# A sparse attention's keys are turned on GpSimd, and queries and keys are transposed inside v's product

## The edit

GpSimd turns the keys (`key_rope`, behind its table copies), and VectorE no longer does. TensorE transposes the queries behind the second unit of v's product and the keys behind its seventh, both into banks 0 to 3, which held k's product, instead of all behind the eighth into banks 0 to 7. ScalarE copies them out between its weight splits, and copies v out last; attention's scores no longer wait for v. VectorE does a weight split in seven of its eight rounds of selection, behind the round instead of ahead of it; the eighth split comes behind attention.

```diff
@@ -176,6 +176,7 @@
 GAINS_AT, FINISH_AT = SEARCHED + 1, SEARCHED + 5
 GATE_RING = 4
 TAIL, DSA_TAIL = 2, 3
+QUERY_ROWS, KEYS_KEPT = 14, 16
 SINGLES = 8
 GROUPS = [range(p, p + GROUP) for p in range(0, PICKS - SINGLES, GROUP)] + [range(p, p + 1)
                                                                               for p in range(PICKS - SINGLES, PICKS)]
@@ -290,6 +291,8 @@
         rstd_ready = sem("rstd_ready")
         scale_ready = sem("scale_ready")
         rows_ready = sem("rows_ready")
+        pool_step = sem("pool_step")
+        key_rows_ready = sem("key_rows_ready")
         turned = sem("turned")
         turned_hi = sem("turned_hi")
         act_ready = sem("act_ready")
@@ -585,6 +588,26 @@
                         pool.indirect_dma_start(row[:, p % ROW_RING, :], None, both_rows[:, :],
                                                 at).then_inc(row_in[p % ROW_RING], 16)
 
+            def key_rope():
+
+                def by_head(at):
+                    return tok(at, D).rearrange("p b (h d) -> p b h d", h=H2)
+
+                cos, sin = (area(at, P).rearrange("p (b d) -> p b d", b=TB).unsqueeze(2)
+                            .broadcast_to([P, TB, H2, P // 2]) for at in (S_ROPE + 512, S_ROPE + 512 + P))
+                k, ra, rb, dst = by_head(A_K), by_head(S_RA), by_head(S_RB), by_head(S_KROT)
+                low, high = slice(0, P // 2), slice(P // 2, P)
+                pool.wait_ge(rows_ready, QUERY_ROWS)
+                pool.wait_ge(acc_kept, KEYS_KEPT)
+                pool.tensor_tensor(ra[:, :, :, low], k[:, :, :, low], cos, ALU.mult)
+                pool.tensor_tensor(rb[:, :, :, low], k[:, :, :, high], sin, ALU.mult)
+                pool.tensor_tensor(ra[:, :, :, high], k[:, :, :, high], cos, ALU.mult)
+                pool.tensor_tensor(rb[:, :, :, high], k[:, :, :, low], sin, ALU.mult).then_inc(pool_step, 1)
+                pool.wait_ge(pool_step, 1)
+                pool.tensor_tensor(dst[:, :, :, low], ra[:, :, :, low], rb[:, :, :, low], ALU.subtract)
+                pool.tensor_tensor(dst[:, :, :, high], ra[:, :, :, high], rb[:, :, :, high],
+                                   ALU.add).then_inc(key_rows_ready, 1)
+
             for i in range(DEPTH):
                 norm()
                 relay(2 * i)
@@ -620,6 +643,7 @@
                 else:
                     copy_up(range(COPIES_MLA + COPIES_UP, NK))
                 if i == 1:
+                    key_rope()
                     pool.wait_ge(o_done, N_PAIRS + DEPTH * H2)
                     pool.dma_start(area(E_SK, 2048), subkeys[i]).then_inc(subkeys_in, 16)
                 norm()
@@ -1051,13 +1075,15 @@
                     t.skip(relu_used, 2)
                     split(2)
                     keep_acc(k_tok, 0)
-                    split(KD)
-                    keep_acc(v_tok, 1)
+                    split(2)
                     keep_turned(area(A_QT, 2048), range(4))
-                    keep_turned(area(A_KT, 2048), range(4, 8))
+                    split(2)
+                    keep_turned(area(A_KT, 2048), range(4))
+                    split(SPLIT - 1)
+                    keep_acc(v_tok, 1, pending=1)
                     attention(S_SM, S_PT)
                 if i == 1:
-                    split(KD - SPLIT)
+                    split(KD - SPLIT + 1)
                     layer_norm([0])
                     turned_whole(2 * i, 0)
                     layer_norm([1])
@@ -1573,23 +1599,20 @@
                     split(2)
                     work, sel = area(S_W, PAIR), area(S_SEL, PAIR)
                     step(dve.tensor_tensor(work, score, area(S_ROPE + 128, PAIR), ALU.add))
-                    dve.wait_ge(acc_kept, t.after(acc_kept))
-                    rope(heads_of(S_KROT, H2, P), heads_of(A_K, H2, P), heads_of(S_RA, H2, P),
-                         heads_of(S_RB, H2, P), wide, 64).then_inc(rows_ready, 1)
+                    t.skip(acc_kept)
 
                     for n in range(KEEP // 8):
-                        if n < KD:
-                            split()
                         dve.max(rank[:, 0:8], work[:, 0:P])
                         step(dve.max(rank[:, 8:16], work[:, P:PAIR]))
                         dve.match_replace(work[:, 0:P], rank[:, 0:8], work[:, 0:P], TAKEN)
                         step(dve.match_replace(work[:, P:PAIR], rank[:, 8:16], work[:, P:PAIR], TAKEN))
-                    split(max(0, KD - KEEP // 8))
+                        if n:
+                            split()
                     t.skip(acc_kept)
                     step(dve.tensor_scalar(sel, work, TAKEN / 2, NEG, ALU.is_gt, ALU.mult))
                     attention(S_SM, sel, P ** -0.5)
                 if i == 1:
-                    split(KD - SPLIT)
+                    split(KD - SPLIT + 1)
                     layer_norm(pending=SPLIT, first_at_once=True)
                 else:
                     split(KD - TAIL)
@@ -2318,15 +2341,19 @@
                     pe.wait_ge(turned_kept, t.after(turned_kept, 3))
                     rows(0, KD, fresh=False, then={3: first_logits, 5: lambda: logits(range(4, H2))})
                     pe.wait_ge(relu_done, t.after(relu_done, 4))
-                    rows(1, KD, fresh=False)
-                    pe.wait_ge(acc_kept, t.after(acc_kept))
-                    pe.wait_ge(rows_ready, t.after(rows_ready))
-                    turn_rows(tok(S_QROT, D), range(4))
-                    pe.wait_ge(acc_kept, t.after(acc_kept))
-                    pe.wait_ge(rows_ready, t.after(rows_ready))
-                    turn_rows(tok(S_KROT, D), range(4, 8))
-                    pe.wait_ge(turned_kept, t.after(turned_kept, 8))
-                    attention(S_SM, S_PT, lambda h: ((kT[:, h, :], qT[:, h, :]),))
+                    def turn_queries():
+                        pe.wait_ge(acc_kept, t.after(acc_kept))
+                        pe.wait_ge(rows_ready, t.after(rows_ready))
+                        turn_rows(tok(S_QROT, D), range(4))
+
+                    def turn_keys():
+                        pe.wait_ge(turned_kept, t.after(turned_kept, 4))
+                        pe.wait_ge(key_rows_ready, 1)
+                        turn_rows(tok(S_KROT, D), range(4))
+
+                    rows(1, KD, fresh=False, then={1: turn_queries, 6: turn_keys})
+                    pe.wait_ge(turned_kept, t.after(turned_kept, 4))
+                    attention(S_SM, S_PT, lambda h: ((kT[:, h, :], qT[:, h, :]),), True)
                 rows(0, KD, fresh=False, by_part=part_done, tail=DSA_TAIL if i else TAIL)
 
 
```

## The program it belongs to

```python
def _dsa_mixer(x, w_in, w_o):
    ...
    h = x @ w_in
    q, k, v, q_idx, k_idx, w_idx = jnp.split(h, [...], axis=-1)
    q = _apply_rope(q.reshape(B, S, 8, 128), cos_h, sin_h)
    k = _apply_rope(k.reshape(B, S, 8, 128), cos_h, sin_h)
    v = v.reshape(B, S, 8, 128)
    ...
    # per query: the 64 best keys by the indexer's score, then softmax over those
    _, sel = lax.top_k(idx_score, topk)
    ...
    o = softmax(q . k[sel] * scale) . v[sel]
    return o @ w_o
```

## Baseline

| | before |
|---|---|
| median of three runs | 2730.16 us (2729.09 to 2736.12) |
| profiled execution, its own time | 2735.61 us |
| span of its trace | 2733.8 us |
| mean granted TensorE clock | 0.987 |
| TensorE busy | 2538.3 us (93%) |
| VectorE busy | 2065.3 us (76%) |
| ScalarE busy | 1274.7 us (47%) |
| GpSimd busy | 1151.2 us (42%) |
| device memory over the span | 343 GB/s |

### Its profile

The page is one execution under the profiler, slowest core; times in us unless marked ns, Lnnn a source line. Parts: engine busy times, 40 slices in busy tenths (PEclk is TensorE's granted clock), DMA queues, the critical chain, the costliest instruction groups (busy, mean ns, idle before and its releaser), DMA issues.

```text
span 2733.8 us, 38880 instructions
## 1 busy us (share of the span) xinstructions
PE 2538.3 (93%) x12724; PEld 1977.8 (72%) x12724; DVE 2065.3 (76%) x4131; ACT 1274.7 (47%) x2159; POOL 1151.2 (42%) x1482
## 2 busy tenths in 40 slices
PE   8999999999999999999999899999988888888777
PEld 7888688888888877899999788887875333433322
DVE  7886688788878876898999567666877776677665
ACT  5555555555555555465555445455552222222222
POOL 4443154244334411277787533332003444444443
PEclk9999999999999999999999999999999999999999
DMA  9996799889879966455555799998849999999998
GB/s 355 378 329 212 293 398 371 276 335 378 317 270 387 366 218 217 160 172 185 181 183 189 247 384 388 385 386 316 283 169 363 422 421 421 415 419 413 421 418 336
DMA packets 217832, 873.30 MB, mean 319 GB/s; under 512 B 38320, under 2 KB 38448, under 8 KB 184048
## 3 DMA queue, kind: packets, MB, share of 16 engines
q0 software_dynamic: 118496, 511.47, 48.0%
q1 hardware_dynamic: 99072, 359.38, 37.0%
q10 hardware_dynamic: 144, 1.05, 0.1%
HBM read 786.70 MB, written 152.17 MB: 343 GB/s over the span
## 4 chain that ended last, share of the span: by engine, by line
PE 58%; DMA 14%; POOL 12%; DVE 7%; issue 5%; ACT 3%; SPq 0%; DVEq 0%; POOLq 0%; ACTq 0%
DMA arena<-both_rows,arena 12%; PE ps L2030 12%; POOL gate_cells L546 12%; PE ps L1909 11%; PE ps L1910 10%; PE ps L1911 10%; PE ps L2032 6%; PE ps L2396 6%; DVE arena L1800 2%; DMA raw<-in_stream 1%; PE ps L2353 1%; ACT w_hi L657 1%; PE ps L2131 1%; DVE w_lo L1127 1%; ACT act_both L686 1%
## 5 line engine op out<-in xcount | busy, mean ns | idle before, releaser
L1127 DVE TENSOR_TENSOR w_lo<-raw,w_hi 128x1024 fp32r<-128x1024 f32 x665 | 811.2, 1223 | 297.1 <-ACT w_hi L657 292.6
L657 ACT ACTIVATE w_hi<-raw 128x1024 fp32r<-128x1024 f32 x665 | 701.8, 1058 | 453.6 <-DMA raw<-in_stream 329.3
L2396 PE MATMUL ps<-arena 128*128 128x512 f32 x1024 | 481.9, 618 | 128.5 <-ACT arena L895 128.4
L2030 PE MATMUL ps<-act_both,w_hi 128*128 128x512 f32 x1408 | 502.3, 399 | 6.7 <-DVE act_both L1155 4.9
L2396 PEld LDWEIGHTS ps<-arena 128*128 128x128 f32 x1024 | 191.8, 195 | 408.0 <-ACT arena L895 208.0
L1800 DVE SCALAR_TENSOR_TENSOR arena<-arena 128x1024 f32<-128x1024 f32 x256 | 313.6, 1225 | 187.4 <-DMA arena<-both_rows,arena 185.5
L585 POOL DMA_INDIRECT arena<-both_rows,arena x256 | 296.0, 1156 | 360.0 <-PE ps L2396 337.6
L518 POOL DMA_DIRECT2D both_rows<-arena x512 | 279.2, 552 | 354.1 <-DVE arena L1226 344.3
L1909 PE MATMUL ps<-w_hi,act_both 128*128 128x512 f32 (+1 forms) x990 | 384.9, 389 | 17.6 <-DVE w_lo L1127 7.2
L2032 PE MATMUL ps<-act_both,w_lo 128*128 128x256 f32 x1408 | 394.8, 280 | 0.0
L1910 PE MATMUL ps<-w_lo,act_both 128*128 128x512 f32 (+1 forms) x990 | 382.8, 387 | 0.0
(11 more groups left out here) (280 smaller groups left out, 3650.8 us busy)
## 6 DMA issues: line engine op xcount, KB each, us to landing
raw<-in_stream SPq DMA_DIRECT2D x675, 512.0 KB, 4.1
arena<-in_stream POOLq DMA_DIRECT2D x128, 512.0 KB, 9.8
both_rows<-arena POOLq DMA_DIRECT2D x512, 128.0 KB, 6.2
both_rows<-in_stream POOLq DMA_DIRECT2D x128, 512.0 KB, 6.9
gate_cells<-hot POOLq DMA_DIRECT2D x32, 512.0 KB, 21.5
hot<-gate_cells POOLq DMA_DIRECT2D x128, 128.0 KB, 6.9
gate_cells<-hot POOLq DMA_INDIRECT x256
arena<-both_rows,arena POOLq DMA_INDIRECT x256, 10.8
```

The source lines that it names most:

```text
L657: act.activation(w_hi[:, u % SPLIT, :], raw[:, u % RAW, :], ACT.Copy).then_inc(hi_done, 1)
L1127: dve.tensor_tensor(w_lo[:, u % RAW, :], raw[:, u % RAW, :], w_hi[:, u % SPLIT, :].bitcast(F32), ALU.subtract).then_inc(lo_done, 1)
L2030: pe.matmul(ps[:, bank, :], high, act_both[:, :, k, :], start=k == 0, stop=k == KD - 1, skip_group_check=True)
L2396: ins = pe.matmul(ps[:, 2 * (n % 2) + half, :], diags[:, p % DIAG_RING, :], row[:, p % ROW_RING, D + 512 * half:D + 512 * half + 512], sta ...
```

## Expected

Weight traffic and attention's start set the end. Rotation from about 1998.4 plus 14 us, transposes and copies 2.7, splits and rounds 8 put attention at about 2023, 16 us later: 2746 us, range 2738 to 2755.

## On the chip

Slower: a run takes 0.64% more time than it did.

| | before | after |
|---|---|---|
| median | 2733.14 us (four runs) | 2753.56 us (four runs, 2750.71 to 2754.62) |
| ratio, 95% interval | | 1.0064, 1.0049 to 1.0078 |
| profiled execution, its own time | 2735.61 us | 2750.71 us |
| span of its trace | 2733.8 us | 2748.9 us |
| VectorE busy | 2065.3 us | 2058.0 us |

The kernel is slower by 0.5% to 0.8%, 13 to 21 us. The ratio is the one measured with its interval; the plain quotient of the two medians would be 1.0075, which lies inside it. Of the work, only the rotation has changed engines: 7 us less on VectorE, 15 us more on GpSimd.

What follows compares the result with a forecast made beforehand.

Steps and rivals of the forecast that it cites:

- The rotation starts when the copies end, 20 us behind k: GpSimd's queue: rotation stands behind the weight copies, starting at about 1998.4, 20 us later than before; k ready since 1978.5.
- Six operations at twice VectorE's time, 14 us: Rotation on GpSimd: six 128x1024 operations, 7 us at VectorE's pitch, 21 at three times; taken as 14, keys ready at 2012.4.
- Transposes and copies, 2.7 us: Behind the turned keys: TensorE's transposes and ScalarE's copies need some 2.7 us more (1.96 and 0.5 a bank).
- ScalarE's and VectorE's splits of the output's weights into high and low parts, with two rounds of selection and the mask, behind the keys, 8 us: Before attention: 1.1 us for ScalarE, three splits of 1.14, two rounds of 1.43 and the mask, together 8 us.
- Everything behind attention moves with it: From attention on: attention starts at about 2023, 16 us later than 2006.71, and everything behind it moves too.
- strongest way to the other side: Keys turned before v's product ends; second transposes and copies fall away, some 4 us, time 2726; faster by over 0.3%: 0.03.

## Review

### Why the prediction was right

The forecast was slower by some 16 us, 2746 us with a range of 2738 to 2755, counted from a median of 2730.16 us before. Measured were 2753.56 us against 2733.14, a ratio of 1.0064 (1.0049 to 1.0078). The mechanism and the size of the loss were right; the time lies near the upper end of the range.

**The main cause: GpSimd turns the keys behind its table copies, so that the rotation's 14 us lie where TensorE already stands waiting for them.** k was out of PSUM at 1975.5 us, but the copies held GpSimd until 1994.23, and the keys were turned at 2008.17. TensorE stopped at 1993.34 and stood 14.97 us. Three runs, each beside the kernel before, bear this out. With the rotation put ahead of GpSimd's last six copies, TensorE's stop was 0.56 us and the kernel's ratio to the one before was 1.0011 (0.9996 to 1.0026). With the rotation given back to VectorE, and all else as changed, it was 1.0004 (0.9989 to 1.0020). With one of the six operations left in its place behind the copies, it was 1.0009 (0.9995 to 1.0022). So neither the place nor the slow engine does it alone: behind the copies one operation of 2.37 us cost nothing that the times resolve, and ahead of them neither did all six.

Point by point:

- *The rotation starts when the copies end, 20 us behind k.* Right: 18.7 us (1975.52 to 1994.23). The copies roughly kept their pace, with the DMA share at 0.96 in this stretch: the last was issued 20.1 us behind the start of k's copying out, and 21.3 before.
- *Six operations at twice VectorE's time, 14 us.* Right: 2.34 us each, 13.94 in all. The price was a guess between VectorE's pace and three times that, and that it hit so closely is in part luck. The Trainium skill (GPSIMD Engine Reference, 4.1 Engine selection) has GpSimd about twice as slow for two-input operations. The trace agrees: 2.34 us against VectorE's 1.22 for 128x1024.
- *Transposes and copies, 2.7 us.* Too small: 4.3 us (2008.17 to 2012.48). The sum took these durations from the trace before, where TensorE had worked up to that point. After the long stop its granted clock stood at 0.50, which is 1.2 GHz, and the sixteen transposes took 3.65 us instead of 1.96. The forecast stop made the work behind it slower, too.
- *ScalarE's and VectorE's splits of the output's weights into high and low parts, with two rounds of selection and the mask, behind the keys, 8 us.* Right in size: 7.8 us (2012.48 to 2020.31). The forecast didn't say that another path runs beside it. With these splits put ahead of the keys only 3.85 us came back (2747.62 us, ratio 1.0047), because TensorE's last unit of v and the scores then set the start.
- *Everything behind attention moves with it.* Right, and a little more: attention started 16.5 us later, counted from k's copying out, and the output's product 17.7, since attention took 20.44 us instead of 19.25. This last us isn't GpSimd's: with the rotation given back to VectorE and the new order kept, attention took 20.45. In both, TensorE does the scores early and then stands (5.09 and 6.28 us) until VectorE has the first heads, and its granted clock is 0.83 on average in attention, against 0.91 before. But with the splits ahead of the keys attention took 20.52 at a granted clock of 1.00, so what lengthens it stays open.

That attention's start was hit to half a us (16.5 for 16) is in part luck: the rotation started 1.2 us sooner behind k than forecast and the transposes and copies took 1.6 longer, and the two nearly cancel.

The trace thus shows 17.7 us between k and the output's product, and the ratio gives 17.5. Of the 17.7, 14.8 go with who turns the keys: so much earlier did the output's product start with the rotation given back to VectorE and all else as changed. The other 2.9 come with the new order, in one trace of each. The medians differ by 20.4 and the two traced executions by 15.1 (in the trace after, k came 2.9 us earlier; why isn't shown). With the four runs of the kernel before spread over 7.4 us, these are not told apart from scatter.

The forecast's strongest way to the other side, that copies ending early would leave a gain of 4 us, wasn't found either: even with the keys in time, in the run that turned them ahead of the copies (2736.65 us against 2733.89) and in the one that turned them on VectorE (2734.77), nothing was gained. The second set of transposes and copies does fall away before attention, but VectorE's last rounds come to stand behind the keys through the order of ScalarE's splits, and attention starts 0.6 and 1.7 us later than before. Whether the new order with the keys in time and those splits ahead of them would be faster than before wasn't tried.

### What to carry to other kernels

Before work is moved to an idle engine, read where it will stand in that engine's program: GpSimd was busy 42% of the time, but its queue was held by waits for copies, and that decided the start. Then ask who asks for the result first, and when; here the slow engine cost nothing that could be measured when its work started 18.5 us sooner behind k, and about its full time when it started as the result was needed. Look, too, for work that an in-order engine has behind the moved wait: here ScalarE's splits of other weights stood behind the turned keys, and VectorE's selection behind these.

### What the runs showed of the hardware that was not expected

VectorE and GpSimd hold each other up. In the run with the splits ahead of the keys, a VectorE subtraction of two 128x1024 operands that elsewhere takes 1.22 us took 9.80 us (1993.18 to 2002.98), beside four GpSimd operations in a row (1992.66 to 2001.89); the mask, a tensor_scalar of 0.35 us, took 2.49. In the run with the rotation ahead of the copies, such subtractions took 2.0 to 3.1 us and the GpSimd operations beside them 3.3 to 3.4 instead of 2.34. VectorE's max and match_replace kept their times (0.41 us for 128x256).

The Trainium skill (SBUF — State Buffer, 🔬 SBUF: two separate sides) calls the port pair that the two engines share an exclusive lock: whichever operation starts first has it for its whole instruction, and a VectorE operation with two SBUF inputs needs it against a GpSimd operation that reads SBUF. The 2.0 and 3.1 us agree with waiting out one GpSimd operation; the 9.80 us are longer than one, so here the loser was passed over several times. In the changed kernel none of this shows, since VectorE had no such work while GpSimd turned the keys.
